# Tokens split before their norm, bias rows read at the end, sums and tail of a two-layer encoder step

### What does this kernel compute?

```python
def rmsnorm(x, g):
    xf = x.astype(jnp.float32)
    y = xf * lax.rsqrt(jnp.mean(xf * xf, axis=-1, keepdims=True) + EPS)
    return (y * g.astype(jnp.float32)).astype(x.dtype)
...
    b = jnp.take(rel_bias, t5_bucket(rel), axis=0)       # rel = key - WINDOW - query
...
    for i in range(DEPTH):
        hp = rmsnorm(xp, pre_norm[i])
        mk_p, mv_p = project_mem(mem_prompt, mem_norm[i], w_mem_kv[i])
...
            q_p, k_p, v_p, qm_p, z_p = split_cols(hp @ w_in_a[j], widths)
...
        xp = xp + rmsnorm(gate_out(o_p, om_p, z_p, w_out[i]), post_norm[i])
```

### What does the change do?

The first weight tile is loaded ahead of the memory, and the tokens behind the eighth tile. Raw tokens times gain are split; the sum of squares follows the first value projection, and keys, queries, gates and values are multiplied by the root as they leave PSUM. `bias_full` is gone: twelve transfers read the bias rows in layer 1. Behind the output projection of layer 0 the squares are summed as each part is evicted. At the end TensorE sums the squares of each half, the first half is turned in the middle of the last product, and the gain is applied before the root is there.

```diff
+        load_tile(0)
         load_mem_half(0)
         load_mem_half(1)
-        load_tile(0)
         load_tile(1)
-        load_x(0)
         load_tile(2)
-        load_x(1)
...
-        load_x(2)
         if sh.past:
-            load_x(3)
+            for q in range(4):
+                load_x(q)
...
-            if w == RING and not sh.past:
-                load_x(3)
+            if w == RING + 1 and not sh.past:
+                for q in range(4):
+                    load_x(q)
...
-            if w == T_HEAD + sh.ring + 1:
-                sp.wait_ge(S("bias_out"), 16)
-                sp.dma_start(a["bias_full"], bass.AP(a["bias_rows"].tensor, CHUNK - 1,
-                                                     [[REL, SWH], [-1, CHUNK], [1, KEYS]])).then_inc(S("bias_full"), 16)
...
-                sp.wait_ge(S("bias_full"), 16)
-                for half in range(2):
-                    src = a["bias_full"].rearrange("(t two) q k -> two q t k", two=2)[half]
-                    sp.dma_start(bias[half * CHUNK:(half + 1) * CHUNK, 0, :, :], src).then_inc(S("bias_in"), 16)
+                sp.wait_ge(S("bias_out"), 16)
+                for t in range(SWT):
+                    src = bass.AP(a["bias_rows"].tensor, 2 * t * REL + CHUNK - 1, [[REL, 2], [-1, CHUNK], [1, KEYS]])
+                    sp.dma_start(bias[:, 0, t, :], src).then_inc(S("bias_in"), 16)
...
+                if name == ("v", 0, 0) and k % 2 == 0:
+                    pe.wait_ge(S("tok_lo"), 2 + k // 2 + 1)
...
-            if n == 5:
-                pe.wait_ge(S("ln_done"), 1)
-                norm_sum(1, NK)
+        def norm_tokens():
+            pe.wait_ge(S("ln_done"), 1)
+            pe.wait_ge(S("bias_sb"), 1)
+            pe.wait_ge(S("sq_summed"), 2)
+            mm(ps[:, NORM_BANK, 0:NK], ones, rs[:, 0:NK], True)
+            for t in range(sh.vblocks):
+                i = mm(ps[:, O_BANK, 2 * P + t:2 * P + t + 1], rs[:, t * P:(t + 1) * P], ones[:, 0:1], t == 0)
+            i.then_inc(S("sum_done"), 1)
 
         def head_values(g):
             s = weight_pair(t_value(g))
             for t in range(sh.vblocks):
-                if g == 0:
-                    pe.wait_ge(S("tok_lo"), 2 + t + 1)
                 values(("v", g, t), (h,) if sh.past else (h[:, :, 0, :], h[:, :, 1, :]), slice(t * P, (t + 1) * P), P, s)
+                if g == 0 and t == 0:
+                    norm_tokens()
...
+            if (half, c) == (1, 1):
+                multiply_group(out, p, gated, KT, False, range(0, KT // 2))
+                moved(pe, ("out1", 0))
+                turn_tiles(("y1t", 0), y_tok[:, 0, :])
+                i = multiply_group(out, p, gated, KT, False, range(KT // 2, KT))
+            else:
+                i = multiply_group(out, p, gated, c * KT, not c)
...
+        def sum_outputs(half):
+            pe.wait_ge(S("sq_done"), 6 + KT + 2 + half + 1)
+            for k in range(half * KT // 2, (half + 1) * KT // 2):
+                i = mm(ps[:, NORM_BANK, 0:NO], ones, y1_sq[:, k, :], k == 0)
+            return i
+        sum_outputs(0)
         moved(pe, ("out1", 1))
         turn_tiles(("y1t", 1), y_tok[:, 1, :])
-        for half in range(2):
-            pe.wait_ge(S("sq_summed"), 4 + half + 1)
-            i = mm(ps[:, NORM_BANK, 0:NO], ones, rs[:, half * NO:(half + 1) * NO], half == 0)
-        i.then_inc(S("sum_done"), 1)
+        sum_outputs(1).then_inc(S("sum_done"), 1)
...
+        def rstd_tokens():
+            act.wait_ge(S("sum_done"), 2)
+            A(rs_tok[:, :], ps[:, O_BANK, 2 * P:2 * P + sh.vblocks], ACT.Ln, bias=eps[:, :], scale=1.0 / D)
+            A(rs[:, 0:NK], ps[:, NORM_BANK, 0:NK], ACT.Ln, bias=eps[:, :], scale=1.0 / D).then_inc(S("ln_done"), 1)
+            act.wait_ge(S("ln_done"), 2)
+            A(rs_tok[:, :], rs_tok[:, :], ACT.Exp, scale=-0.5)
+            A(rs[:, 0:NK], rs[:, 0:NK], ACT.Exp, scale=-0.5).then_inc(S("rstd_done"), 1)
...
+        split_hi(0)
         round_mem(0, 0)
+        square_mem(0)
         round_mem(0, 1)
-        split_hi(0)
-        for half in range(2):
-            act.wait_ge(S(f"mem_in{half}"), 16)
-        squares(mem_sq[:, :, :], mt[:, :, :])
         split_hi(1)
-        square_x(0)
-        split_hi(2)
-        square_x(1)
-        split_hi(3)
-        split_hi(4)
+        square_mem(1)
+        for w in range(2, RING):
+            split_hi(w)
         act.wait_ge(S("consts_r"), 2)
         rstd(0, MEM + MT, rs_mem)
-        split_hi(5)
-        square_x(2)
         split_hi(6)
-        square_x(3)
         split_hi(7)
+        round_x(0)
+        square_x(0)
+        round_x(1)
+        square_x(1)
+        round_x(2)
+        round_x(3)
         split_hi(T_V)
         split_hi(T_V + 1)
-        rstd(1, NK, rs, ps[:, NORM_BANK, :])
-        for t in range(0 if sh.past else sh.vblocks):
-            act.wait_ge(S("tok_scaled"), t + 1)
-            cols = slice(t * P, (t + 1) * P)
-            A(h[:, :, 0, cols], x_tok[:, :, cols], ACT.Copy).then_inc(S("tok_hi"), 1)
+        square_x(2)
+        square_x(3)
+        rstd_tokens()
...
-            i = A(y_sq[:, m, :], yT[:, m, :], ACT.Square)
-            if m == KT - 1:
-                i.then_inc(S("sq_done"), 1)
+            squares(y_sq[:, m, :], yT[:, m, :])
...
+        rstd(2, NQ)
         split_hi(RING_TILES - 3)
-        rstd(2, NQ)
         split_hi(RING_TILES - 2)
+        for half in range(2):
+            ks = slice(half * KT // 2, (half + 1) * KT // 2)
+            act.wait_ge(S("x_new"), half + 1)
+            squares(y_sq[:, ks, :], x_res[:, ks, :])
         split_hi(RING_TILES - 1)
-        act.wait_ge(S("x_new"), 2)
-        squares(y_sq[:, :, :], x_res[:, :, :])
         rstd(3, NQ)
...
-            ks = slice(half * KT // 2, (half + 1) * KT // 2)
-            moved(act, ("y1t", half))
-            squares(y1_sq[:, ks, :], y1[:, ks, :])
+            projected(act, ("y1t", half))
+            squares(by_tile(y1_sq, half * GT), turned_tiles(("y1t", half)))
...
+        def sum_output(m):
+            dve.wait_ge(S("sq_done"), 6 + m + 1)
+            i = V.tensor_tensor(rs[:, 0:NQ], y_sq[:, 0, :] if m == 1 else rs[:, 0:NQ], y_sq[:, m, :], ALU.add)
+            if m < KT - 1:
...
-        def scale_block(t):
-            cols = slice(t * P, (t + 1) * P)
-            dst = h if sh.past else x_tok
-            for k in range(KT):
-                i = V.scalar_tensor_tensor(out=dst[:, k, cols], in0=x_tok[:, k, cols], scalar=gains[:, 0, 0, k:k + 1],
-                                           in1=ps[:, NORM_BANK, cols], op0=ALU.mult, op1=ALU.mult)
-            i.then_inc(S("tok_lo" if sh.past else "tok_scaled"), 1)
-        def rest_block(t):
-            cols = slice(t * P, (t + 1) * P)
-            dve.wait_ge(S("tok_hi"), 2 + t + 1)
-            V.tensor_tensor(h[:, :, 1, cols], x_tok[:, :, cols], h[:, :, 0, cols].bitcast(F32), ALU.subtract).then_inc(
-                S("tok_lo"), 1)
...
+                dve.wait_ge(S("tok_hi"), 2 + q + 1)
+                for k in quarter:
+                    i = V.scalar_tensor_tensor(out=h[:, k, 1, :], in0=x_tok[:, k, :], scalar=gains[:, 0, 0, k:k + 1],
+                                               in1=h[:, k, 0, :].bitcast(F32), op0=ALU.mult, op1=ALU.subtract)
+            i.then_inc(S("tok_lo"), 1)
...
-        mem_keys_evac(0, 0)
-        mem_keys_evac(0, 1)
-        split_lo(5)
-        sum_x(2)
-        mem_keys_evac(0, 2)
-        mem_keys_evac(0, 3)
-        sum_x(3)
+        for m in range(MH):
+            mem_keys_evac(0, m)
+        dve.wait_ge(S("bias_ready"), 1)
+        V.tensor_copy(bias_rows[0:SWH, :], ps[0:SWH, O_BANK, 0:REL]).then_inc(S("bias_sb"), 1)
         split_lo(7)
-        dve.wait_ge(S("rstd_done"), 2)
-        scale_block(0)
-        for t in range(0 if sh.past else sh.vblocks):
-            if t < sh.vblocks - 1:
-                scale_block(t + 1)
-            rest_block(t)
-            if t == 0:
-                mem_values_evac(0, 0, 0)
-                mem_values_evac(0, 1, 0)
-        if sh.past:
-            mem_values_evac(0, 0, 0)
-            mem_values_evac(0, 1, 0)
+        rest_x(0)
+        mem_values_evac(0, 0, 0)
+        rest_x(1)
+        mem_values_evac(0, 1, 0)
+        sum_x(0)
+        rest_x(2)
+        sum_x(1)
+        rest_x(3)
+        split_lo(9)
         mem_values_evac(0, 0, 1)
         mem_values_evac(0, 1, 1)
-        V.tensor_copy(bias_rows[0:SWH, :], ps[0:SWH, O_BANK, 0:REL]).then_inc(S("bias_sb"), 1)
+        sum_x(2)
+        sum_x(3)
+        dve.wait_ge(S("rstd_done"), 2)
...
-            done(V.tensor_copy(vtok[:, t, g * 2 * P:(g + 1) * 2 * P], ps[:, bank(name), 0:2 * P]), name)
+            done(V.tensor_scalar(vtok[:, t, g * 2 * P:(g + 1) * 2 * P], ps[:, bank(name), 0:2 * P], rs_tok[:, t:t + 1], None,
+                                 ALU.mult), name)
...
-            chain(V.tensor_scalar(dst, ps[:, b, 0:NQ], scale, None, ALU.mult))
```

(199 more changed lines are left out.)

### Where does the old version spend its time?

One profiled execution on the slowest core, in us unless ns is written; L12 is line 12 of the kernel. 1 busy time (PEld: TensorE's weight loads), 2 busy tenths in 40 slices (PEclk: granted clock), 3 DMA queues, 4 the chain that ended last, 5 costly groups with the idle time before them and its releaser, 6 DMA issues.

```text
span 494.9 us, 8546 instructions; the slowest of 8 cores (474.3 to 494.9 us)
## 1 busy us (share of the span) xinstructions
PE 438.0 (89%) x3054; PEld 396.5 (80%) x3054; DVE 278.9 (56%) x507; ACT 183.1 (37%) x290; POOL 153.9 (31%) x68
## 2 busy tenths in 40 slices
PE   0798899999999937999999999999876999999970
PEld 0787899998999837999999999999875998666650
DVE  1877621233883436678676667787469933364412
ACT  3764311153242241554555444553536200133300
POOL 0453643387250415344455554430000000000000
PEclk9999999999999986999999999999999999999985
DMA  6977133398023861355423434246998899899001
GB/s 160 301 248 245 42 104 102 103 270 228 7 80 118 154 201 46 112 189 180 159 96 130 132 132 129 93 165 224 325 337 279 310 328 250 295 315 331 23 0 27
DMA packets 29967, 86.26 MB, mean 174 GB/s; under 512 B 5352, under 2 KB 10016, under 8 KB 29920
## 3 DMA queue, kind: packets, MB, share of 16 engines
q1 hardware_dynamic: 29920, 85.66, 55.7%
HBM read 82.18 MB, written 4.64 MB: 175 GB/s over the span
## 4 chain that ended last, share of the span: by engine, by line
PE 72%; DMA 10%; DVE 9%; issue 3%; SPq 2%; ACT 2%; DVEq 0%; ACTq 0%
PE ps L699 70%; DMA prompt_w_in<-weights 7%; DMA prompt_x_tok<-x 3%; PE ps L702 2%; DVE prompt_x_tok L1393 2%; DVE prompt_sig L1510 1%; DVE prompt_w_lo L1409 1%; SPq L522 1%; DVE prompt_mh_lo L1370 1%; DVE prompt_rstd L1353 1%; DVE prompt_sig L1511 1%; DVE prompt_h L1401 0%; SPq L542 0%; ACT prompt_w_hi L1143 0%; SPq L531 0%
## 5 line engine op out<-in xcount | busy, mean ns | idle before, releaser
L680 POOL TENSOR_TENSOR prompt_w_lo<-prompt_w_in,prompt_w_hi 128x1024 fp32r<-128x1024 f32 x64 | 153.7, 2424 | 179.2 <-ACT prompt_w_hi L1143 100.1
L699 PE MATMUL ps<-prompt_h,prompt_w_hi 128*128 128x384 f32 (+1 forms) x448 | 136.1, 377 | 0.0
L1143 ACT ACTIVATE prompt_w_hi<-prompt_w_in 128x1024 fp32r<-128x1024 f32 x88 | 91.3, 1053 | 90.2 <-DMA prompt_w_in<-weights 90.1
L699 PE MATMUL ps<-prompt_h,prompt_w_lo 128*128 128x192 f32 (+1 forms) x352 | 102.2, 290 | 0.0
L699 PEld LDWEIGHTS ps<-prompt_h,prompt_w_hi 128*128 128x128 f32 x448 | 84.2, 190 | 7.5
L699 PE MATMUL ps<-prompt_w_hi,prompt_h 128*128 128x256 f32 x384 | 70.2, 284 | 4.1 <-DVE prompt_mem_v L1438 3.5
L699 PEld LDWEIGHTS ps<-prompt_h,prompt_w_lo 128*128 128x128 f32 x352 | 67.7, 192 | 4.2
L699 PEld LDWEIGHTS ps<-prompt_w_hi,prompt_h 128*128 128x128 f32 x384 | 60.2, 192 | 5.0 <-issue 5.0
L699 PE MATMUL ps<-prompt_w_lo,prompt_h 128*128 128x256 f32 x192 | 54.3, 283 | 0.0
L699 PE MATMUL ps<-prompt_u,prompt_w_hi 128*128 128x384 f32 x128 | 37.1, 361 | 5.1 <-DVE prompt_w_lo L1409 5.1
L1409 DVE TENSOR_TENSOR prompt_w_lo<-prompt_w_in,prompt_w_hi 128x1024 fp32r<-128x1024 f32 x24 | 30.2, 1274 | 13.1 <-ACT prompt_w_hi L1143 12.6
(11 more groups left out here) (177 smaller groups left out, 689.5 us busy)
## 6 DMA issues: line engine op xcount, KB each, us to landing
prompt_w_in<-weights SPq DMA_DIRECT2D x88, 512.0 KB, 5.6
prompt_w<-weights SPq DMA_DIRECT2D x26, 1024.0 KB, 11.3
prompt_mem_tok<-mem SPq DMA_DIRECT2D x4, 512.0 KB, 6.0
prompt_x_tok<-x SPq DMA_DIRECT2D x4, 512.0 KB, 12.8
bias_full<-bias_rows SPq DMA_DIRECT2D x1, 1152.0 KB
prompt_bias<-bias_full SPq DMA_DIRECT2D x2, 576.0 KB, 12.9
out_mk<-prompt_mem_kT SPq DMA_DIRECT2D x2, 512.0 KB, 10.1
out_mv<-prompt_mem_v SPq DMA_DIRECT2D x2, 512.0 KB, 11.5
```

The lines of the kernel that those rows point to most:

```text
L680: G.tensor_tensor(w_lo[:, s, :, :], w_in[:, s, :, :], w_hi[:, s, :, :].bitcast(F32), ALU.subtract).then_inc(S("w_lo_done"), 1)
L699: return nc.tensor.matmul(out, lhs, rhs, start=start, stop=True, skip_group_check=True)
L1143: A(w_hi[:, w % RING, :, :], w_in[:, w % RING, :, :], ACT.Copy).then_inc(S("w_hi_done"), 1)
```

### What were the times without the change?

| | |
|---|---|
| median of 3 runs | 496.34 us (495.86 to 498.38) |
| profiled execution, its own time | 496.46 us |
| its span, slowest core (core 5) | 494.9 us |
| spans of the cores | 474.3 (core 7, sample branch) to 494.9 us |
| TensorE, VectorE, ScalarE, GpSimd busy | 438.0, 278.9, 183.1, 153.9 us |
| median landing of a ring tile, of the two bias loads | 5.6, 12.9 us |
| granted TensorE clock, 165 to 175, 175 to 195, 195 to 210 us | 1.00, 0.66, 1.00 |
| DMA engines' busy share, 340 to 360, 380 to 395 us | 0.96, 0.91 |

### What was predicted before the run?

The slowest core, core 5 (494.9 us), was taken as mostly TensorE-bound, so only TensorE's waits and the tail could give time back. Gains of 21 us less 3 us charged made net 18 us: 478 us, range 469 to 486 us (8 in 10).

### Faster or slower?

Change in run time: +2.1%.

The change makes the kernel slower. Its four executions took 507.99 to 518.55 us (median 513.34), those of the kernel before 495.86 to 500.49 us (median 497.36). The ratio is 1.021, with a 95% interval of 1.0153 to 1.0267. Executions in which a group of cores showed a lower clock than the rest are left out of the ratios, and of the times that are compared from here on; that leaves 507.99 and 508.83 us for the change.

What follows compares the result with a forecast made beforehand.

Steps and rivals of the forecast that it cites:

- the charge of 3 us: Query and gate evictions, layer 1's bias load: one more VectorE pass each and twelve small transfers instead of two cost 3 us.
- The strongest way to the other side: Layer 1: twelve transfers land over 20 us late, holding scores and weights; with doubled VectorE passes about 503 us.
- The slower side: Whole kernel: slower by over 0.5%, chance 0.03.
- The expansion's removal: First head: dropping the device-memory copy that delays a weight tile takes back 10 us, plus 2 us from the clock.
- The other gains: Outside the bias part: 3 us token norm, 1 us first tile, 2 us sums of squares, 3 us end.
- The token norm: Ahead of the value projections: tokens split raw, so the 3.5 us wait for memory-value evictions mostly goes, 3 us.
- The first tile: Kernel start: first weight tile loaded ahead takes 1 us of the opening 14.4 us wait.
- The sums after the output projection: Summing squares beside the output evictions takes 2 us of the 4.2 us wait for the root.
- The end: Kernel end: earlier first half, sums on TensorE and pre-applied gains save 3 us.
- The extra VectorE passes: Every query and gate eviction has one more VectorE pass; charged 3 us together with the twelve bias transfers.

Runs made afterwards that it cites:

- the uneven step: Kernel after the change, twelve bias transfers reading weight rows instead, the second 64 rows of each one row later than at one step: 504.64 us, ratio 1.0098.

### Why was the prediction wrong?

**The main cause.** The change was forecast to bring the kernel to 478 us and brought it to 508. The step that failed is the charge of 3 us for the twelve transfers of the bias load and one more VectorE pass at each query and gate eviction together. The load by itself cost 21 to 25 us against twelve transfers of the same size at an even step. The charge counted the transfers and not the engines that they run on. Each of the twelve reads its source as 2 heads times 64 rows, with an uneven step between the heads. Such a transfer keeps about two of the 16 DMA engines busy: share 0.14, two or three packets under way, 42 GB/s, 2.26 us for 96 KB. SyncE stands in each issue for about that time, 27.6 us in all, and the layer's weights wait behind it; VectorE waits 26.2 us for the bias, TensorE 22.8 us for the query behind it, and then runs at the lower clock (0.50 granted from 430 to 440 us). That this is the cause was shown by a pair of kernels that read weight rows in place of the bias and differ in nothing but one row of the step: with 128 rows at an even step, twelve transfers of the same size issue in 0.52 us each and the kernel takes 483.29 us; with the second 64 rows one row later they issue in 2.26 us and it takes 504.64 us. And the kernel before with nothing but its bias load changed to the twelve transfers takes 507.95 to 508.50 us, as much as the whole change.

The Trainium skill has a rule for this: "DMA: Bandwidth & Descriptors", section "Why a DMA increments its semaphore by 16 and not by 1", splits a copy over the largest number of engines, at most 16, that divides the outermost count above one on both sides. That is 2 for 2 heads against 128 partitions, and by that rule the share would be about 2/16 = 0.125 (an estimate); the trace's 0.14 is close to it.

**The strongest way to the other side** had the twelve transfers land over 20 us late and hold scores and weights together, at about 503 us, and blamed the few kilobytes that they all read. Its time and its place were near what came, its reason was not: rows spread over the weights were as slow to load (2.26 us an issue) once their step was uneven. The slower side got 3 chances in 100. The change in the source's shape stood in the diff, and the loads before it, 64 partitions each, stood beside it: the shape was to be compared, not only the count.

**The expansion's removal** (the copy of the bias rows from device memory to device memory during the heads) was taken as 10 us of wait and 2 us of clock, and that was right. With the even step and without the expansion the kernel takes 483.29 us; with the rest of the change and the expansion kept it takes 494.90 us at best, 11.6 us more. TensorE's wait in the first head falls from 11.1 us on the slowest core before (7.5 us on core 2) to 0.3 us on core 2, and the granted clock from 175 to 195 us, 0.66 on the slowest core before, is 1.00 on all seven prompt cores. The bias load used this gain up. With the load at the even step the kernel's 483.29 us lie inside the forecast range of 469 to 486 us; the 5 us above 478 are mostly other gains that did not come.

**The other gains** were taken as 9 us: 3 for the token norm, 1 for the first tile, 2 for the sums after the output projection, 3 for the end. Together with the extra VectorE passes they are worth about nothing: the kernel before with its bias load alone changed, without any of them, takes 507.95 to 508.50 us, the whole change 507.99 and 508.83 us. The stages show where each went. These are medians over the seven prompt cores of the profiled runs, worked out from the start times of VectorE's instructions, in us. "Bias part alone" is that kernel; "even step" is the whole change with its bias transfers reading 128 rows at one step:

| stage | before | bias part alone | whole change | even step |
|---|---|---|---|---|
| start to the first value eviction | 54.9 | 54.7 | 54.7 | 53.6 |
| first to last value eviction | 99.0 | 99.0 | 100.3 | 100.4 |
| first to last carry of the heads (one a head) | 164.3 | 152.6 | 154.5 | 154.5 |
| first output eviction to layer 1's input | 54.4 | 55.4 | 54.4 | 54.2 |
| layer 1's input to its first query's eviction | 23.4 | 45.7 | 46.5 | 22.7 |
| first copy of the last product to the last residual | 11.7 | 11.7 | 8.8 | 8.8 |

- The token norm: the wait of 3.4 us for memory-value evictions on core 2 went, but one of 3.9 us for the split of a weight tile came. The second value tile's split is now VectorE's and comes behind the tokens' rests and sums, at 46.15 us. All seven prompt cores have this wait (3.8 to 4.2 us; before, their waits from 36 to 60 us sum to 3.4 to 5.8 us), and the granted clock from 40 to 50 us is 0.73 in their median, 0.87 before. The first values leave at about 54.7 us either way.
- The first tile: with it ahead, the memory's first half lands later; ScalarE begins to round it at 11.87 instead of 9.47 us, and TensorE's opening wait on core 2 is 15.5 instead of 14.2 us (median of the prompt cores 13.8 instead of 13.6). A gain of 1 us was forecast, and none came.
- The sums after the output projection: the wait for the root fell from 4.2 to 2.8 us and the stage is 1.0 us shorter than with the bias part alone, but as long as before; 2 us were forecast.
- The end: 2.9 us shorter, as forecast (3 us).
- The extra VectorE passes: the values take 1.3 us longer and the heads 1.9 us, 3.2 us, as much as was charged for the passes and the twelve transfers together. That the passes did it is not shown: TensorE stands still for nothing over the values on any prompt core, and over the heads for 0.65 us in the median, 0.3 us without the passes. Where the rest of the 3.2 us comes from stays open.

The terms add up to what was measured: 496 us before, about 12 back from the expansion, about 0 from the rest, and 21 to 25 lost in the bias load (21.4 us for moving half of each transfer by one row, 25 us from 483.29 to the real load's 508). As these come from differences of the same times, the table is the check: with the bias part alone the heads take 11.7 us less than before and the way to layer 1's first query 22.3 us more.

### What carries over to other kernels?

Before a transfer is reshaped, look at the outermost count of both its sides: here 2 instead of 128 cost 21 us for 1.2 MB. A slow transfer on an in-order queue can cost twice, by its own lateness and by all that waits behind its issue (here TensorE's wait was for the first, and the weights were only issued late), so look at the duration of the issues and at the DMA share, not at the bytes alone. And a wait that is taken away ahead of a stage is only a gain if no other input of that stage comes just as late: list all of them with their times first.

### What did the hardware show that was not expected?

The duration of an issue on SyncE was no constant. The same form of instruction, 96 KB into 128 partitions, took 0.52 us with 128 source rows at one step and 2.26 us with 2 times 64, close to the time in which the windows' 42 GB/s move one such transfer (2.3 us); the first of the slow twelve took 0.60 us with the real load and 0.63 us with the uneven step. This fits an issue that waits, in the steady run, for room behind the earlier transfers; that it does, and how much room there is, was not measured. The slow stretch also shows two or three packets under way at a time, where the even step shows 14 to 17.
